# Braiding the threshold searches of two tiles in a sparse-attention block, with scores made four tiles ahead

## Chip, cores and metric

The kernel runs on one Trainium2 chip, on all 8 of its cores. Each core takes one element of the batch through the whole block, and the cores exchange nothing. The metric is device time in microseconds of the slowest core. A core has these engines: PE (TensorE, matrix products, with PEld for its weight loads), DVE (VectorE), ACT (ScalarE), POOL (GpSimd) and SP (SyncE). They run side by side, each through its own queue in order, and wait for one another by semaphores.

## What is computed

For each batch element 16 meta tokens are set ahead of 2048 tokens (T = 2064), and one layer is run: a sparse attention and a multi-scale pooling, gated and added to the stream, and then a mixture of 32 experts. The change lies in the sparse attention. A small indexer scores all keys for each query, the 256 best admissible keys are kept, and the attention runs over them:

```python
admissible = key_chunk[None, :] <= qc[:, None]
rel = jax.nn.relu(jnp.einsum('bqhd,bsd->bqhs', qi, ik))
score = jnp.einsum('bqhs,bqh->bqs', rel, qw)
score = jnp.where(admissible[None], score, -jnp.inf)
_, sel = lax.top_k(score, k_top)
c_sel = jax.vmap(lambda cb, ib: cb[ib])(c, sel)
logits = jnp.einsum('bqhc,bqkc->bqhk', qa, c_sel).astype(jnp.float32) * ATTN_SCALE
p = jax.nn.softmax(logits, axis=-1).astype(c.dtype)
o_lat = jnp.einsum('bqhk,bqkc->bqhc', p, c_sel)
o = jnp.einsum('bqhc,chd->bqhd', o_lat, w_uv)
```

## The kernel before

The kernel goes through the normalisation and the input projections, the pooling, the sparse attention, the gated merge, and the experts; between the stages stand barriers at which all engines and DMAs meet. The attention stage works on 16 query tiles of 128 queries. Tile j sees S = 16 + 128 (j + 1) keys, and the tiles are taken in the order j = 0, 2, 4, ..., 14, 15, 13, ..., 1 (`ordr`). I call the p-th of them tile p (p from 0), so that S is 144, 400, 656, 912, 1168, 1424, 1680, 1936, 2064, 1808, 1552, 1296, 1040, 784, 528, 272.

No gather is used for the selection. The kernel finds for each query a threshold that 256 scores exceed, and turns it into an additive mask over the keys. For one tile there are these steps:

- **Scores** (`score_units`): POOL builds diagonal matrices of the head weights (L803); for each chunk of up to 512 keys and each pair of heads PE multiplies (L815), ACT applies the relu (L820), PE sums the heads (L830), and ACT copies the finished chunk to a float32 score row (L787).
- **Search** (`select_steps`), all on DVE: `init` takes the largest absolute score (L947), adds the bias of the last block (L950) and prepares the step widths (L953). Then 16 halvings follow, each of three instructions: count the scores above the middle (L966, which the trace shows as two rows, the pass and the read of its accumulator), compare the count with 256 and choose the step (L970), move the middle (L974). `fin` gives the threshold (L980) and writes the mask row `mb` (L983).
- **Masks** (`mask_units`): PE transposes `mb` in groups of four blocks (L922), and DVE copies each group out (L928, L935).
- **Queries** (`query_units`): projection (L862), absorption into the latent space (L877), the absolute value on DVE (L883), and a bound on the logits (L893 on PE, its maximum L897 and then L902, L904 on DVE) that the exponentials use.
- **Attention** (`attend_logits`, `attend_values`): for each of two halves of the heads and each block of keys, PE makes the logits and adds the mask by a product with the identity (L1006, L1007), ACT takes the exponential (L1010), and PE accumulates values and sums (L1024, L1025). At the end of a half ACT makes the reciprocals (L1032, L1034), POOL scales (L1036), and after the second half PE projects the values (L1049, L1050; `values_out`).

The main loop runs over periods p = -3 to 15. A period emits the attention of tile p blended with masks and queries of tile p+1 and scores of tile p+3, and spreads the search of tile p+2 over its length. So each period holds one whole search, and `mb`, the search's small columns `bis` and two score rows are enough. Within a period the mask groups stand first:

```python
cq = mask_units(p + 1) + query_units(p + 1)
sc_u = score_units(p + 3)
pick = select_steps(p + 2)
```

The helper that records an operation works out its waits from the buffers that it names. Every instruction that needs an earlier result waits on a semaphore, also where the earlier one ran on the same engine; only PE is exempt. POOL's queue also carries, all along the stage, 96 DMAs that convert the experts' weights to bfloat16 in DRAM, and at its start the loads of the merge's weights `w_ba` and `w_bp`. After the stage a barrier follows, then the loads of the merge (`w_in`, L121).

## Time and profile before

| | us |
|---|---|
| median of 3 runs | 1594.75 |
| lowest and highest run | 1588.33, 1602.79 |
| the profiled execution | 1590.17 |
| its span, first to last instruction of the slowest core | 1588.6 |
| spans of the 8 cores | 1551.5 to 1588.6 |

The profile is that of the slowest core (core 7). It gives the busy time of each engine, the same in 40 equal slices, the chain of work that ended last, and groups of instructions by line; behind it stands the trace, from which instructions in order of time, waits and busy times of any stretch can be read. Busy time counts neither the gaps in which an engine waits for a semaphore nor the wait instructions themselves. PEclk is the TensorE clock that was granted, as a share of 2.4 GHz.

### The profile page before, as it was taken

Reading aid. Unit: us, or ns where it says so; the run is one execution under the profiler, and the core shown is the slowest. Engines: PE = TensorE matmul, PEld = TensorE weight load, DVE = VectorE, ACT = ScalarE, POOL = GpSimd, SP = SyncE. Lnnn points to the kernel's source line nnn. Section 1 sums busy time; section 2 is a strip of 40 time slices with the busy share of each in tenths; the row PEclk is TensorE's granted clock in tenths of the full one; section 3 lists DMA queues with packets and bytes.
Section 4 is the critical chain, followed back from the end, with each engine's and each line's share of the span. In section 5 each row is a group of like instructions: output and inputs, shape, how many; then the busy total and the mean of one; then the engine's idle time right before and its main releaser. Section 6 shows DMA issues by size and latency. Waiting matters only on the chain.

```text
span 1588.6 us, 23058 instructions; the slowest of 8 cores (1551.5 to 1588.6 us)
## 1 busy us (share of the span) xinstructions
PE 1086.4 (68%) x6598; PEld 553.0 (35%) x6598; DVE 902.3 (57%) x1778; ACT 729.2 (46%) x1363; POOL 288.4 (18%) x305
## 2 busy tenths in 40 slices
PE   2588557678679788888876899969444777778000
PEld 1444223233233233333333344424334454554000
DVE  3434678888898888777872234323472222223176
ACT  5634345667568587677665222213312333323122
POOL 2043411112112112122111000000004333342000
PEclk9999567889889898999998899989656999999555
DMA  9301923574765767766640822035523888896593
GB/s 192 98 1 28 114 39 53 80 91 59 82 83 68 90 89 84 94 82 88 89 59 1 106 27 27 1 84 160 168 89 121 275 274 299 274 299 222 178 304 154
DMA packets 76322, 187.73 MB, mean 118 GB/s; under 512 B 18792, under 2 KB 30568, under 8 KB 72096
## 3 DMA queue, kind: packets, MB, share of 16 engines
q0 software_dynamic: 51264, 87.55, 36.3%
q1 hardware_dynamic: 22624, 90.25, 18.3%
q10 hardware_dynamic: 2304, 8.39, 1.3%
q8 instruction: 59, 0.97, 0.2%
q14 instruction: 71, 0.58, 0.1%
HBM read 223.33 MB, written 88.08 MB: 196 GB/s over the span
## 4 chain that ended last, share of the span: by engine, by line
PE 40%; DVE 28%; issue 10%; DMA 8%; ACT 6%; another core or an unknown queue 3%; POOL 1%; DVEq 1%; SPq 1%; ACTq 0%; POOLq 0%
DVE R L966 16%; PE ps L1180 7%; PE ps L1525 5%; PE ps L1549 4%; PE ps L1255 3%; DMA R<-x 3%; DMA R<-y_rows 3%; DVE R L970 2%; DVE R L974 2%; PE ps L621 2%; PE ps L1006 2%; PE ps L1024 2%; PE ps L1172 2%; PE ps L1164 2%
## 5 line engine op out<-in xcount | busy, mean ns | idle before, releaser
L966 DVE TENSOR_SCALAR_CACHE_REDUCE R<-R 128x400 bf16<-128x400 f32 (+14 forms) x240 | 342.1, 1425 | 17.7 <-DVE R L974 0.5
L1010 ACT ACTIVATE R<-ps,R 128x512 bf16<-128x512 f32 x304 | 209.7, 695 | 128.4 <-PE ps L1007 117.1
L820 ACT ACTIVATE R<-ps 128x400 bf16<-128x400 f32 (+14 forms) x352 | 158.7, 509 | 69.5 <-PE ps L815 67.1
L1036 POOL TENSOR_TENSOR R<-R 128x512 bf16<-128x512 f32 x32 | 41.0, 1283 | 570.8 <-ACT R L1034 484.3
L1006 PE MATMUL ps<-R 128*128 128x512 bf16 x304 | 126.0, 414 | 18.1 <-DVE R L897 16.3
L1024 PE MATMUL ps<-R 128*128 128x512 bf16 x304 | 126.2, 415 | 9.3 <-ACT R L1032 8.9
L1007 PE MATMUL ps<-R 128*128 128x512 bf16 x304 | 126.2, 415 | 0.0
L1025 PE MATMUL ps<-R 128*128 128x512 bf16 x304 | 125.2, 412 | 0.0
L1180 PE MATMUL ps<-R 128*128 128x512 bf16 x512 | 118.0, 384 | 5.6 <-DMA R<-w_in 5.6
L830 PE MATMUL ps<-R 128*128 128x400 bf16 (+14 forms) x352 | 103.0, 371 | 7.3 <-ACT R L787 2.4
L1525 PE MATMUL ps<-R 128*128 128x192 bf16 x1024 | 93.0, 251 | 0.8 <-issue 0.8
L1525 PEld LDWEIGHTS ps<-R 128*128 128x128 bf16 x1024 | 85.4, 100 | 15.8 <-issue 15.4
L1549 PE MATMUL ps<-R 128*128 128x512 bf16 (+1 forms) x256 | 82.6, 439 | 11.5 <-ACT R L1558 9.5
L815 PE MATMUL ps<-R 32*128 32x400 bf16 (+14 forms) x352 | 70.1, 378 | 29.6 <-DVE R L897 26.1
L1532 DVE TENSOR_TENSOR R<-R,ps 128x384 bf16<-128x384 f32 x32 | 17.7, 554 | 110.0 <-remote 58.4
L974 DVE SCALAR_TENSOR_TENSOR R<-R 128x1 f32<-128x1 f32 x240 | 60.2, 251 | 28.3 <-DVE R L970 1.1
L129 POOL DMA_INDIRECT y_rows<-R x48 | 47.6, 993 | 156.3 <-DVE R L1561 73.0
L1499 PE MATMUL ps<-R 128*128 128x128 bf16 x384 | 32.2, 239 | 63.3 <-ACT R L1507 47.7
L1192 DVE TENSOR_TENSOR R<-R,ps 128x512 f32<-128x512 f32 x32 | 22.0, 687 | 94.1 <-ACT R L1188 61.7
L1180 PEld LDWEIGHTS ps<-R 128*128 128x128 bf16 x512 | 50.4, 99 | 68.6 <-issue 9.7
L1255 PE MATMUL ps<-R 128*128 128x512 bf16 x256 | 57.1, 386 | 15.6 <-DVE R L1260 13.1
L1561 DVE COPY R<-ps 128x512 f32<-128x512 f32 x64 | 44.1, 690 | 41.6 <-PE ps L1549 40.0
(205 smaller groups left out, 1822.2 us busy)
## 6 DMA issues: line engine op xcount, KB each, us to landing
R<-expert_bf SPq DMA_DIRECT2D x32, 1024.0 KB, 5.0
R<-x SPq DMA_DIRECT2D x32, 512.0 KB, 4.5
expert_bf<-w_eg POOLq DMA_DIRECT2D x32, 512.0 KB, 10.3
expert_bf<-w_eu POOLq DMA_DIRECT2D x32, 512.0 KB
expert_bf<-w_ed POOLq DMA_DIRECT2D x32, 512.0 KB
R<-expert_bf SPq DMA_DIRECT2D x32, 512.0 KB, 5.5
R<-y_rows SPq DMA_DIRECT2D x16, 1024.0 KB, 8.8
out<-R ACTq DMA_DIRECT2D x16, 512.0 KB, 2.7
```

Source lines behind the costliest of these rows:

```text
L820: pg.op('act', lambda e, bx=bx, ri=ri: e.activation(out=rbuf[ri][:, 0:n], in_=banks[bx][:, 0:n], func=AF.Relu), reads=[PB[bx]], writes=[B( ...
L830: pg.op('pe', lambda e, h=h, ri=ri: e.matmul(banks[PSS][:, 0:n], lhsT=dg[:, h, :], rhs=rbuf[ri][:, 0:n], start=(h == 0), stop=(h == 7)), r ...
L966: pg.op('dve', lambda e: e.tensor_scalar(out=junkbf[:, 0:S], in0=sc[:, 0:S], scalar1=mids[:, n_ - 1:n_], scalar2=None, op0=ALU.is_ge, op1= ...
L1006: e.matmul(banks[bl][:, 0:512], lhsT=cnT[:, kc0:kc0 + 128], rhs=qrhs, start=True, stop=False)
L1007: return e.matmul(banks[bl][:, 0:512], lhsT=ident_bf, rhs=mrow, start=False, stop=True)
L1010: pg.op('act', lambda e: e.activation(out=pT[pi], in_=banks[bl][:, 0:512], func=AF.Exp, scale=ATTN_SCALE, bias=negsh[:, par:par + 1]), rea ...
L1024: e.matmul(banks[bO][:, 0:512], lhsT=ckeys[:, i, 0:128], rhs=pT[pi], start=first, stop=last_)
L1025: return e.matmul(banks[bS][:, 0:512], lhsT=ones_bf, rhs=pT[pi], start=first, stop=last_)
L1180: last = e.matmul(banks[bk][:, 0:512], lhsT=wt[:, kc, n4 * 128:(n4 + 1) * 128], rhs=uT[:, kc, c0:c0 + 512], start=(kc == 0), stop=(kc == K ...
L1255: last = e.matmul(banks[bk][:, 0:512], lhsT=mergedT[:, nn, 128 * j:128 * (j + 1)], rhs=w_out[:, nn, 512 * hh:512 * (hh + 1)], start=(nn == ...
L1525: last = e.matmul(banks[bk][:, CAP * fh:CAP * (fh + 1)], lhsT=w[:, c_:c_ + 128], rhs=xt_[:, kc, :], start=(kc == 0), stop=(kc == KC - 1))
L1549: last = e.matmul(banks[bk][lo:hi_, 0:512], lhsT=hd[:, f, t0:t1_], rhs=w[:, 4096 + 1024 * f + 512 * hh:4096 + 1024 * f + 512 * (hh + 1)], ...
```

## The change

- The search of a tile is cut into two halves of 8 rounds. Period p runs the second half of tile p+2 and the first half of tile p+3, and a new function `braid` interleaves them: count, count, then the two compares and the two moves. The small columns exist twice (`bis2`), and buffers are tracked column by column.
- Scores are made 4 tiles ahead, in three score rows in place of two. The third lies where `w_ba` had been loaded, so `w_ba` and `w_bp` are loaded at the start of period 14, on POOL's queue as before. The loop starts at p = -4.
- The mask groups stand after the first four of the seven query units.
- `values_out` is emitted four attention steps later (fewer for the last tile).
- The last item of a period's search is held back to the period's end.

```diff
-        bis = carve('R2', F32, [P, 4 * (NIT + 2)])
+        bis2 = [carve('R2', F32, [P, 4 * (NIT + 2)]) for _ in range(2)]
...
-            pg.dma('pool', w_ba, wba_d.rearrange("(m p) n -> p m n", p=128),
-                   writes=[B('w_ba'), B('gbc', 0), B('gbc', 1)])
-            pg.dma('pool', w_bp, wbp_d.rearrange("(m p) n -> p m n", p=128),
-                   writes=[B('w_bp'), B('xt', 0), B('xt', 1)])
...
-        score2 = [score, carve('R2', F32, [P, T])]
+        score3 = [score, carve('R2', F32, [P, T]), carve_at('R0', off_idle, F32, [P, T])]
...
-            def halve(n_):
+            def count(n_):
                 pg.op('dve', lambda e: e.tensor_scalar(
                     out=junkbf[:, 0:S], in0=sc[:, 0:S], scalar1=mids[:, n_ - 1:n_], scalar2=None,
                     op0=ALU.is_ge, op1=ALU.add, accum_out=cnts[:, n_ - 1:n_]),
-                    reads=scb + [B('mid', n_ - 1)], writes=[B('junkbf'), B('cnt', n_)])
+                    reads=scb + [MID[n_ - 1]], writes=[B('junkbf'), CNT[n_]])
+
+            def weigh(n_):
                 pg.op('dve', lambda e: e.scalar_tensor_tensor(
                     out=dds[:, n_ - 1:n_], in0=cnts[:, n_ - 1:n_], scalar=KTOP - 0.5, in1=Wc[:, n_ - 1:n_],
...
+            def move(n_):
                 pg.op('dve', lambda e: e.scalar_tensor_tensor(
                     out=mids[:, n_:n_ + 1], in0=dds[:, n_ - 1:n_], scalar=Wc[:, n_:n_ + 1], in1=mids[:, n_ - 1:n_],
...
-            return [init] + [lambda n_=n_: halve(n_) for n_ in range(1, NIT + 1)] + [fin]
+            rounds = [[lambda n_=n_: count(n_), lambda n_=n_: weigh(n_), lambda n_=n_: move(n_)] for n_ in range(1, NIT + 1)]
+            return [[init] + rounds[:NIT // 2], rounds[NIT // 2:] + [fin]]
+
+        def braid(old, new):
+            out = []
+            a = list(old)
+            b = list(new)
+            while a or b:
+                x = a.pop(0) if a else None
+                y = b.pop(0) if b else None
+                both = [u for u in (x, y) if u is not None]
+                solo = [u for u in both if not isinstance(u, list)]
+                trip = [u for u in both if isinstance(u, list)]
+                out += solo
+                if trip:
+                    out += [u[0] for u in trip]
+                    out.append(lambda trip=trip: [f() for k in (1, 2) for f in [u[k] for u in trip]])
+            return out
...
-        for p in range(-3, NT):
+        for p in range(-4, NT):
             steps = []
+            if p == NT - 2:
+                pg.dma('pool', w_ba, wba_d.rearrange("(m p) n -> p m n", p=128),
+                       writes=[B('w_ba')] + [B('score', 2, c) for c in range(5)])
+                pg.dma('pool', w_bp, wbp_d.rearrange("(m p) n -> p m n", p=128),
+                       writes=[B('w_bp')] + [B('score', 2, c) for c in range(5)])
...
-            cq = mask_units(p + 1) + query_units(p + 1) if 0 <= p + 1 < NT else []
-            sc_u = score_units(p + 3) if p + 3 < NT else []
+            qu = query_units(p + 1) if 0 <= p + 1 < NT else []
+            mu = mask_units(p + 1) if 0 <= p + 1 < NT else []
+            cq = qu[:4] + mu + qu[4:]
+            sc_u = score_units(p + 4) if 0 <= p + 4 < NT else []
...
-            pick = select_steps(p + 2) if 0 <= p + 2 < NT else []
+            pick = braid(select_steps(p + 2)[1] if 0 <= p + 2 < NT else [],
+                         select_steps(p + 3)[0] if 0 <= p + 3 < NT else [])
...
                         if q == 1:
-                            late = [lambda pp=pp: values_out(pp)]
+                            late.append((min(4, ordr[min(pp + 1, NT - 1)] + 1), lambda pp=pp: values_out(pp)))
                 acc += w
                 spend(w)
-                upto = int(round(len(pick) * acc / tot))
+                upto = min(int(round(len(pick) * acc / tot)), max(len(pick) - 1, 0))
```

The first place is DVE's queue inside period 3, where the kernel before searches tile 5 (S = 1424). Its rounds stand there one behind the other; the two 128x1 rows of a round are L970 (compare) and L974 (move), and each waits for the row ahead of it.

```order
L966 TENSOR_SCALAR R<-R 128x1424 [waits sem_dve]
L970 SCALAR_TENSOR_TENSOR R<-R 128x1 [waits sem_dve]
L974 SCALAR_TENSOR_TENSOR R<-R 128x1 [waits sem_dve]
L883 SCALAR_TENSOR_TENSOR R<-R 128x512 [waits sem_act]
L966 TENSOR_SCALAR R<-R 128x1424 [waits sem_dve]
```

In the changed kernel the same stretch holds tile 5 (second half) and tile 6 (first half, S = 1680). L959 is the count there, L965 the compare, L970 the move, L874 the absolute value of the queries.

```order
L959 TENSOR_SCALAR R<-R 128x1424 [waits sem_dve]
L959 TENSOR_SCALAR R<-R 128x1680 [waits sem_dve]
L965 SCALAR_TENSOR_TENSOR R<-R 128x1
L965 SCALAR_TENSOR_TENSOR R<-R 128x1 [waits sem_dve]
L970 SCALAR_TENSOR_TENSOR R<-R 128x1 [waits sem_dve] x2
L874 SCALAR_TENSOR_TENSOR R<-R 128x512 [waits sem_act]
L959 TENSOR_SCALAR R<-R 128x1424 [waits sem_dve]
```

Two rounds have moved into one another: behind each count or small row now stands one of the other tile. One of the six rows has no wait left; the second count has one, since both counts write the same scratch row.

The second place is PE's queue at the start of period 4. Before, the first mask group of tile 5 (L922) follows the last attention steps of period 3 and one logits-and-values step ahead of everything else:

```order
L1024 MATMUL ps<-R 128x512 [waits sem_act]
L1025 MATMUL ps<-R 128x512
L922 MATMUL ps<-R 128x128 [waits sem_dve]
L922 MATMUL ps<-R 128x128 x3
L1006 MATMUL ps<-R 128x512
L1007 MATMUL ps<-R 128x512
L1049 MATMUL ps<-R 128x128 [waits sem_pool]
```

In the changed kernel a query projection (L853) stands at that place; L1018, L1019, L1036 and L1037 are the attention products, L806 and L821 the scores.

```order
L1036 MATMUL ps<-R 128x512 [waits sem_act]
L1037 MATMUL ps<-R 128x512
L853 MATMUL ps<-R 128x128 x16
L1018 MATMUL ps<-R 128x512
L1019 MATMUL ps<-R 128x512
L1036 MATMUL ps<-R 128x512 [waits sem_act]
L1037 MATMUL ps<-R 128x512
L806 MATMUL ps<-R 128x416 x2
```

The first mask group (L913) has moved some 60 rows back in PE's queue, behind both projections and both absorptions, and the value projection of the tile before (L1061, L1062) some 25 rows.

On POOL's queue the two weight loads now stand behind the scaling of the second half of tile 13 (L1036 before, L1048 now) and ahead of the four scalings of tiles 14 and 15 and the merge's loads. As the diff shows, both loads name the same score row, so the second waits for the first.

## Rows read from the trace of the kernel before

**Rows 1.** The page's fourth part: the chain that ended last, by line, shares of the span.
```profile
DVE R L966 16%; PE ps L1180 7%; PE ps L1525 5%; PE ps L1549 4%; PE ps L1255 3%; DMA R<-x 3%; DMA R<-y_rows 3%; DVE R L970 2%; DVE R L974 2%; PE ps L621 2%; PE ps L1006 2%; PE ps L1024 2%; PE ps L1172 2%; PE ps L1164 2%
```
**Rows 2.** DVE's timeline (start, length, instruction, idle before): where the stretches end.
```profile
171.55 0.30 DVE L947 TENSOR_REDUCE R<-R 128x1 f32<-128x144 f32 x1
...
595.64 2.53 DVE L980 TENSOR_TENSOR R<-R 128x1 f32<-128x1 f32 x1
...
840.36 0.16 DVE L980 TENSOR_TENSOR R<-R 128x1 f32<-128x1 f32 x1
```
**Rows 3.** Three stretches: length, busy us PE, PEld, DVE, ACT, POOL; clock, DMA share.
```profile
171.50:595.60 424.10, 309.64 (x1671) 129.28 (x1667) 362.76 (x724) 271.03 (x527) 72.78 (x83) 0.82 0.61 77
595.60:840.40 244.80, 198.93 (x1146) 92.41 (x1146) 192.74 (x481) 165.86 (x307) 45.95 (x53) 0.91 0.64 80
840.40:871.50 31.10, 20.12 (x135) 10.70 (x135) 4.16 (x10) 19.90 (x34) 6.31 (x5) 0.90 0.00 1
```
**Rows 4.** Waits from 163 to 870 us: who for whom, total, times, longest.
```profile
PE ps L922 <- DVE R L983: 45.9, 11, 7.1
...
DVE R L928 <- PE ps L922: 24.4, 15, 5.3
```
**Rows 5.** The same view from 595.6 to 840.4 us.
```profile
DVE R L928 <- PE ps L922: 15.3, 5, 5.3
```
**Rows 6.** DVE's timeline inside period 6, two rounds of tile 8.
```profile
506.64 2.36 DVE L966 TENSOR_SCALAR_CACHE_REDUCE R<-R 128x2064 bf16<-128x2064 f32 x1
508.93 0.08 DVE L966 DVE_READ_ACCUMULATOR R<-R 128x1 f32 x1
509.12 0.16 DVE L970 SCALAR_TENSOR_TENSOR R<-R 128x1 f32<-128x1 f32 x1
509.39 0.22 DVE L974 SCALAR_TENSOR_TENSOR R<-R 128x1 f32<-128x1 f32 x1
509.74 2.36 DVE L966 TENSOR_SCALAR_CACHE_REDUCE R<-R 128x2064 bf16<-128x2064 f32 x1
...
512.48 0.22 DVE L974 SCALAR_TENSOR_TENSOR R<-R 128x1 f32<-128x1 f32 x1
512.62 0.68 DVE L883 SCALAR_TENSOR_TENSOR R<-R 128x512 bf16<-128x512 bf16 x1
513.22 2.35 DVE L966 TENSOR_SCALAR_CACHE_REDUCE R<-R 128x2064 bf16<-128x2064 f32 x1
```
**Rows 7.** DVE's groups by line and shape: count, busy us, mean ns, idle before.
```profile
L966 DVE TENSOR_SCALAR_CACHE_REDUCE R<-R 128x1552 bf16<-128x1552 f32 x16 | 29.2, 1824 | 1.0
L883 DVE SCALAR_TENSOR_TENSOR R<-R 128x512 bf16<-128x512 bf16 x32 | 23.6, 737 | 10.3 <-ACT R L787 10.3
L897 DVE TENSOR_REDUCE R<-ps 128x1 f32<-128x512 f32 x32 | 21.7, 684 | 1.2 <-PE ps L893 1.2
L935 DVE COPY R<-ps 128x512 bf16<-128x512 bf16 x18 | 7.6, 420 | 3.5 <-PE ps L922 3.5
```
**Rows 8.** PE's timeline: products in mid-stream and behind a wait, and a value projection.
```profile
501.08 0.38 PE L1007 MATMUL ps<-R 128*128 128x512 bf16 x1
...
523.50 0.59 PE L893 MATMUL ps<-R 128*128 128x128 bf16 x4 [5.99 <-DVE R L897]
523.88 0.63 PE L1006 MATMUL ps<-R 128*128 128x512 bf16 x1
...
859.74 0.22 PE L1049 MATMUL ps<-R 128*128 128x128 bf16 x1 [3.23 <-POOL R L1036]
```
**Rows 9.** POOL's timeline at the end of the stage.
```profile
841.28 1.25 POOL L1036 TENSOR_TENSOR R<-R 128x512 bf16<-128x512 f32 x1 [11.58 <-ACT R L1034]
...
872.50 0.95 POOL L121 DMA_DIRECT2D R<-w_in  x1 [2.82 <-ACT R L787]
```
**Rows 10.** DMA issues: KB and us from issue to landing.
```profile
R<-w_bp POOLq DMA_DIRECT2D x1, 1024.0 KB, 17.9
```

More of the change, by code:

```diff
@@ L768, in build @@
         ckb = [B('ckeys', c) for c in range(17)] + [B('ckeys_ones')]
-        mids = bis[:, 0:NIT + 2]
-        cnts = bis[:, NIT + 2:2 * (NIT + 2)]
-        dds = bis[:, 2 * (NIT + 2):3 * (NIT + 2)]
-        Wc = bis[:, 3 * (NIT + 2):4 * (NIT + 2)]
         assert cursor['R3'] <= W_Q_OFF, cursor['R3']
-        score2 = [score, carve('R2', F32, [P, T])]
+        score3 = [score, carve('R2', F32, [P, T]), carve_at('R0', off_idle, F32, [P, T])]
         negsh = carve('R2', F32, [P, 8])
@@ L795, in scbufs @@
         def scbufs(p):
-            return [B('score', p % 2, c) for c in range(len(chunks_of(ordr[p])))]
+            return [B('score', p % 3, c) for c in range(len(chunks_of(ordr[p])))]
         def score_units(p):
             j, par = ordr[p], p % 2
-            sc, dg = score2[par], diag2[par]
+            sc, dg = score3[p % 3], diag2[par]
             def make_diag():
@@ L833, in gather_heads @@
                 if pair == 3:
-                    act_copy(sc[:, c0:c1], banks[PSS][:, 0:n], [PB[PSS]], [B('score', par, ch)])
+                    act_copy(sc[:, c0:c1], banks[PSS][:, 0:n], [PB[PSS]], [B('score', p % 3, ch)])
             items = [(ch, c0, c1, pair) for ch, (c0, c1) in enumerate(chunks_of(j)) for pair in range(4)]
@@ L941, in select_steps @@
             S = 16 + 128 * (j + 1)
-            sc = score2[par]
+            sc = score3[p % 3]
             scb = scbufs(p)
+            mids, cnts, dds, Wc = [bis2[par][:, q * (NIT + 2):(q + 1) * (NIT + 2)] for q in range(4)]
+            MID, CNT, DD, WC = [[B(nm, par, n_) for n_ in range(NIT + 2)] for nm in ('mid', 'cnt', 'dd', 'Wc')]
             def init():
@@ L954, in init @@
                                                        op0=ALU.mult, op1=ALU.add),
-                      reads=Rb + [B('pow2')], writes=[B('Wc')])
-                pg.op('dve', lambda e: e.memset(mids[:, 0:1], 0.0), writes=[B('mid', 0)])
+                      reads=Rb + [B('pow2')], writes=[WC[0]])
+                pg.op('dve', lambda e: e.memset(mids[:, 0:1], 0.0), writes=[MID[0]])
             def short():
                 pg.op('dve', lambda e: e.tensor_reduce(out=cnts[:, 0:1], in_=Wc[:, 1:NIT + 1], axis=AX.X, op=ALU.add),
-                      reads=[B('Wc')], writes=[B('cnt', 1)])
+                      reads=[WC[0]], writes=[CNT[1]])
                 pg.op('dve', lambda e: e.tensor_scalar(out=mids[:, NIT:NIT + 1], in0=cnts[:, 0:1], scalar1=-1.0,
                                                        scalar2=None, op0=ALU.mult),
-                      reads=[B('cnt', 1)], writes=[B('mid', NIT)])
-            def halve(n_):
+                      reads=[CNT[1]], writes=[MID[NIT]])
+            def count(n_):
                 pg.op('dve', lambda e: e.tensor_scalar(
@@ L973, in halve @@
-                    reads=[B('cnt', n_), B('Wc')], writes=[B('dd', n_)])
+                    op0=ALU.is_ge, op1=ALU.mult), reads=[CNT[n_], WC[0]], writes=[DD[n_]])
+            def move(n_):
                 pg.op('dve', lambda e: e.scalar_tensor_tensor(
                     out=mids[:, n_:n_ + 1], in0=dds[:, n_ - 1:n_], scalar=Wc[:, n_:n_ + 1], in1=mids[:, n_ - 1:n_],
-                    op0=ALU.subtract, op1=ALU.add),
-                    reads=[B('dd', n_), B('Wc'), B('mid', n_ - 1)], writes=[B('mid', n_)])
+                    op0=ALU.subtract, op1=ALU.add), reads=[DD[n_], WC[0], MID[n_ - 1]], writes=[MID[n_]])
@@ L979, in fin @@
             def fin():
-                pg.op('dve', lambda e: e.tensor_tensor(out=thr[:, 0:1], in0=mids[:, NIT:NIT + 1], in1=Wc[:, NIT:NIT + 1],
-                                                       op=ALU.subtract),
-                      reads=[B('mid', NIT), B('Wc')], writes=[B('thr')])
-                pg.op('dve', lambda e: e.tensor_scalar(out=mb[:, 0:S], in0=sc[:, 0:S], scalar1=thr[:, 0:1],
+                pg.op('dve', lambda e: e.tensor_tensor(out=thr[:, par:par + 1], in0=mids[:, NIT:NIT + 1],
+                                                       in1=Wc[:, NIT:NIT + 1], op=ALU.subtract),
+                      reads=[MID[NIT], WC[0]], writes=[B('thr', par)])
@@ L984, in fin @@
+                pg.op('dve', lambda e: e.tensor_scalar(out=mb[:, 0:S], in0=sc[:, 0:S], scalar1=thr[:, par:par + 1],
                                                        scalar2=NEG, op0=ALU.is_lt, op1=ALU.mult),
-                      reads=scb + [B('thr')], writes=[B('mb')])
+                      reads=scb + [B('thr', par)], writes=[B('mb')])
             if S <= KTOP:
-                return [init, short, fin]
-            return [init] + [lambda n_=n_: halve(n_) for n_ in range(1, NIT + 1)] + [fin]
+                return [[init], [short, fin]]
@@ L1106, in build @@
                     attend_logits(what + LEAD)
-                    for f in late:
-                        f()
-                    late = []
+                    late = [(n - 1, f) for n, f in late]
+                    while late and late[0][0] <= 0:
+                        late.pop(0)[1]()
                     if attend_values(what):
@@ L1122, in build @@
                 f()
-        for f in late:
+        for _, f in late:
             f()
```

1 line of the change is left out of this document (removed).

## The prediction

> **What bounds the kernel now.** I read the chain of waits first. Its largest line by far is L966, the counting pass of the threshold search on DVE, with 16% of the span, and L970 and L974, the two small steps behind each count, add 2% each [rows 1]. No other stage has a DVE line there, so the change can pay only in the attention stage. I cut that stage by DVE's own timeline: it begins at 171.5 us with the first `init`, period 7 ends at 595.6 and period 13 at 840.4 with a threshold (L980) [rows 2], and the merge's loads start at 872.5 [rows 9]. In the first stretch (424.1 us) DVE is busy 362.8 us and PE 309.6; in the second (244.8 us) PE is busy 198.9 and DVE 192.7 [rows 3]. Busy time leaves DVE's semaphore gaps out, so DVE fills nearly all of the first stretch; in the second both do. The table of waits says how they meet: PE waits 45.9 us in all, up to 7.1 at a time, for the mask row (L983) before its first transposes, and DVE then waits 24.4 us for those transposes [rows 4], of which 15.3 lie in the second stretch [rows 5].
>
> **The braid.** One round at S = 2064 takes 3.10 us from count to count (506.64 to 509.74): 2.29 to the accumulator read, 0.19 to the compare, 0.27 to the move, 0.35 to the next count [rows 6]. So 0.74 us of each round beyond the 2.36 us pass is chain. What an instruction without a wait costs stands in the next round: 0.14 us after the move, where the waiting count comes 0.35 after it [rows 6]. I lay a braided pair out with these spacings. First count at 0; its read at 2.29; second count at 2.48 (it waits for the first, 0.19); its read at 4.77; first compare at once, 4.84; second compare 0.19 behind its read, 4.96; first move 0.27 behind its compare, 5.11; second move 5.25; next count 0.35 behind the first move, 5.46. Two rounds take 6.20 now, so a pair saves 0.74. From below: if no two of the small rows overlap, the pair's chain is 0.19 + 0.08 + 0.16 + 0.16 + 0.22 + 0.35 = 1.16 us against 1.62 (3.10 less 2.29, doubled), a saving of 0.46; from above, without the wait of the second count, 0.9. A loss would need a count that gets longer for its neighbour, and the counts read one row each, as before. I take 0.74, since it uses measured spacings alone. Periods -1 to 12 hold seven pairs each, 98 in all (their first and last rounds run singly, because `init` and `fin` shift the halves): 98 x 0.74 = 72.5 us of DVE time.
>
> The Trainium skill speaks against this. Its page "VectorE: DVE Perf Modes", section "The DRAIN you can't avoid", says that the pipe has to empty after every operation and that chaining without semaphores saves nothing. By that a pair saves 0, and the sum is that of the rival "no overlap at all" below. The trace disagrees for the step just shown, 0.14 against 0.35 us [rows 6], but no braided stretch is in it.
>
> **What the gaps covered.** Other work on DVE hides in the chain today. A 0.68 us L883 lengthens its round to 3.48, by 0.38 [rows 6]; between two counts it would cost its 0.60 spacing less the 0.11 that the second count waits beyond the read's own 0.08, 0.49. There are 32 each of L883 and L897 [rows 7], so 64 x 0.11 = 7 us. By the code 28 mask copies stand between rounds (each tile's first group stands at the head of a period); a 512-wide one lasts 0.42 [rows 7], I add 0.2 each, 6 us (0 to 12). Together +13.
>
> **Moves.** Half a search is done one period earlier, so the first stretch gains the first half of tile 10 (S = 1552): 8 rounds of 1.82 + 0.74 [rows 6, 7] and an `init`, one more pass over the row and small steps, which I estimate at 2.4, together 23 us, and the second stretch loses it. The later masks take DVE's wait at each period's head away: behind `fin` the next counts follow. The tile's query projections cover PE there. I count 24.4 in full as gone where DVE leads (9.1 first, 15.3 second) [rows 4, 5]; what is late next is PE itself.
>
> **First stretch**, bound by DVE: 63 pairs x 0.74 = 46.6 off, 8 on for lost cover, 23 on for the shift, 9.1 off: 424.1 - 24.7 = 399.4. I take 401. With 0.46 a pair it is 418; with 0.9 and the cover free, 382, but PE, though busy for 309.6 us, still waits for DVE at the bounds, so I stop at 392.
>
> **Second stretch.** DVE: 35 pairs x 0.74 = 25.9 off, 5 on, 23 off, 15.3 off: 244.8 - 59 = 186. That is below PE's 198.9 busy us [rows 3], so PE takes over as the bound here. I take 200: PE's present busy time with hardly any wait. It could fall to 186, as PE's clock (0.91 now) rises and a little score work (tile 11's) moves out; it could stay at 222 if half of PE's 45.9 idle us (244.8 - 198.9) remains. So here the braid's own 25.9 is worth only some 12.
>
> **End.** From 840.4 to the end (31.1 us) DVE works 4.2 us [rows 3]. PE's value projection waits 3.23 us for POOL's scaling at 859.74 [rows 8]; emitted later, it finds it done. The last one can't be moved, so 3 off: 28. The weights `w_ba` and `w_bp` now load here. In the old place they were issued together and the second landed after 17.9 us [rows 10]; now the second waits for the first, and POOL's queue waits with it. Issued behind the scaling at 841.3, with 31 us to the merge's loads at 872.5 [rows 9], some 20 us fit, and the scaling 11 us later is next in the queue, about when the first load has landed. I cost it at nothing, up to +12 if the conversions still fill the DMA queues.
>
> **Sum.** First stretch -23, second -45, end -3: -71 us of the profiled execution's 1590.2 (span 1588.6), 1519. The median of the runs shown lies 4.6 us higher, and the prediction is for that: 1594.75 - 71 = 1524.
>
> **Rivals.**
> - *PE and DVE stay coupled.* Half of the first stretch's gain (412) and half of PE's idle time in the second (222) are lost to mutual waits: -12 - 23 - 3 = -38, 1557. For it: PE meets DVE at every mask copy and bound, and now waits there for two counts in a row. Against: five rotating banks give it room. 0.18.
> - *No overlap at all.* Each small step keeps its full spacing, whatever stands beside it, and a pair saves 0. The first stretch becomes 401 + 47 = 448, the second is bound by DVE at 186 + 26 = 212: +24 - 33 - 3 = -12, 1583, no measurable change. The 0.14 us step [rows 6] speaks against it. 0.06. (The page named above says this.)
> - *Everything fits:* 392, 186 and 24: -32 - 59 - 7 = -98, 1497. It needs PE at full clock. 0.10.
> - *Slower by TensorE's clock.* The same product lasts 0.38 us in mid-stream and 0.63 behind a 5.99 us wait [rows 8], that is at 2.4 and at 1.2 GHz. Granted is 0.82 in the first stretch and 0.91 in the second [rows 3]; at full clock PE's work would be 309.6 x 0.82 + 198.9 x 0.91 = 435 us. If waits that are shorter but more frequent kept PE at half clock, it would need 870 us where both stretches take 669 now: some 200 us slower, 1795. The point is a mean clock of 435 / 669 = 0.65; below it the kernel is slower than before. The long waits (for L983 and for L883, L897) are what lets the clock fall, and they shrink, so 0.03.
> - The forecast, with DVE binding first and PE second: 0.63.
>
> The range leaves out most of the 1583 and 1795 cases and the far ends of the others: 1498 to 1562. A difference of 1% (16 us) is about what a measurement of this kernel can tell from no change; faster means below 1579. The forecast, "everything fits" and the coupled case lie there, 0.91, same 0.06, slower 0.03.
>
> **What would show it.** Right: in the changed trace a pair of counts at S = 2064 and 1808 stands some 5.2 us from the next, against 5.9 for two such rounds now; DVE's waits for the transposes fall under 8 us, PE's for the mask row are near zero; the granted clock rises in both stretches; in the second, PE is busy over 90%. Wrong: pair spacings as long as two single rounds (then the rule holds), PE waits of several us at the mask copies or bounds (the coupled case), a clock below 0.8, or a wait for `w_bp` ahead of the merge.

## The result and the profile after

| | before | after |
|---|---|---|
| median of 4 runs, us | 1595.59 | 1496.39 |
| lowest and highest, us | 1588.33, 1602.79 | 1494.01, 1497.07 |
| span of the profiled execution, us | 1588.6 | 1494.3 |

The ratio is 0.9376, with a 95% interval of 0.9332 to 0.942: the changed kernel is 6.2% faster, 99 us by the medians shown. The forecast was 71 us less, 1524; the time lies 28 us below it and 2 below the low end of the range. In ratios disturbed runs are left out, the medians further down hold all runs, and the stretches of values_now and best are those of a core on the die that was not disturbed in their profiled execution; so where two kernels are compared I use the ratio or the stretches.

Where the time went shows the page's line of the chain that ended last, which answers to [rows 1] (the counting pass is now L959, the compare L965, the move L970):

```profile
DVE R L959 11%; PE ps L1200 7%; PE ps L1545 5%; PE ps L1569 4%; PE ps L1275 3%; DMA R<-y_rows 3%; PE ps L1036 2%; PE ps L821 2%; PE ps L621 2%; PE ps L1018 2%; PE ps L1037 2%; PE ps L1019 2%; DMA R<-x 2%; PE ps L1184 2%
```

Count, compare and move were 20% of the span in the chain; the count has 11% left, the other two have gone from the list, and of PE's attention and score lines five now have 2% each (L1036, L821, L1018, L1037, L1019), where two had it. The first two stretches of [rows 3], cut at the same places of the program (first `init` at 170.25 us; the `init` of period 8 at 564.89, which begins the part that [rows 3] began with period 7's last threshold; last threshold at 749.51), with the same columns:

```profile
170.20:564.90 394.70, 316.83 (x1716) 132.03 (x1715) 370.80 (x766) 279.94 (x552) 73.01 (x86) 0.87 0.67 81
564.90:749.50 184.60, 168.73 (x1096) 83.73 (x1097) 167.75 (x443) 152.95 (x281) 42.71 (x50) 1.00 0.78 103
```

The first stretch is 29 us shorter, the second 60, the end as long as before (32.3 us from the last threshold to the merge's first load at 781.84, against 32.1). So the stage accounts for 90 of the 99 us. Outside it nothing was changed, and there cores differ among themselves: the spans of the 8 cores reach from 1465.2 to 1494.3, while every core's stage is alike. The rest of this text reads the stage by its two stretches.

DVE's timeline in a braided period (S = 2064 and 1808), to set against [rows 6]:

```profile
476.76 2.36 DVE L959 TENSOR_SCALAR_CACHE_REDUCE R<-R 128x2064 bf16<-128x2064 f32 x1
479.04 0.08 DVE L959 DVE_READ_ACCUMULATOR R<-R 128x1 f32 x1
479.04 0.69 DVE L874 SCALAR_TENSOR_TENSOR R<-R 128x512 bf16<-128x512 bf16 x1
479.65 2.09 DVE L959 TENSOR_SCALAR_CACHE_REDUCE R<-R 128x1808 bf16<-128x1808 f32 x1
481.66 0.08 DVE L959 DVE_READ_ACCUMULATOR R<-R 128x1 f32 x1
481.66 0.35 DVE L965 SCALAR_TENSOR_TENSOR R<-R 128x1 f32<-128x1 f32 x2
481.96 0.38 DVE L970 SCALAR_TENSOR_TENSOR R<-R 128x1 f32<-128x1 f32 x2
482.31 2.36 DVE L959 TENSOR_SCALAR_CACHE_REDUCE R<-R 128x2064 bf16<-128x2064 f32 x1
...
494.76 2.35 DVE L959 TENSOR_SCALAR_CACHE_REDUCE R<-R 128x2064 bf16<-128x2064 f32 x1
497.04 0.08 DVE L959 DVE_READ_ACCUMULATOR R<-R 128x1 f32 x1
497.25 2.10 DVE L959 TENSOR_SCALAR_CACHE_REDUCE R<-R 128x1808 bf16<-128x1808 f32 x1
...
499.87 0.69 DVE L888 TENSOR_REDUCE R<-ps 128x1 f32<-128x512 f32 x1
```

A pair takes 5.55 us from count to count (476.76 to 482.31) with an absolute value (L874) between its counts, which takes 0.61 there (479.04 to 479.65). Where nothing stands between, the second count starts 0.21 behind the read (497.04 to 497.25). A bare pair is thus 5.55 - 0.61 + 0.21 = 5.15 us. Some of the waits from 163 to 780 us, to set beside [rows 4] (transposes are L913 now, mask copies L919 and L926, scores L806, logits L1018, the bound's product L884, the value projection L1061, the scaling L1048):

```profile
PE ps L806 <- DVE R L926: 15.0, 10, 4.4
PE ps L806 <- DVE R L965: 11.7, 6, 3.5
PE ps L884 <- DVE R L874: 6.5, 1, 6.5
PE ps L913 <- DVE R L926: 5.2, 3, 2.6
PE ps L1018 <- DVE R L926: 4.7, 4, 2.0
PE ps L1061 <- POOL R L1048: 0.3, 1, 0.3
DVE R L919 <- PE ps L1019: 0.2, 1, 0.2
```

PE's 45.9 us for the mask row and DVE's 24.4 us for the transposes are gone; PE's longest remaining wait for a copy is 4.4 us. One row of the kernel before that stood in neither group of the prediction belongs beside the one for L1061: its second stretch, the same view from 595.64 to 840.36.

```profile
PE ps L1049 <- POOL R L1036: 19.5, 6, 3.3
```

There PE waited 19.5 us for POOL's scaling in front of the value projection, six times. The prediction had the single wait of 3.23 us at the stage's end [rows 8] and counted that one.

### The profile page after: what moved, and what is told of

It is laid out like the page before. It is cut to its first block, busy times and chain, and to the rows that moved or that the text cites. A ratio compares the mean times of both kernels' runs of the same rounds, so it can differ in the third digit from the quotient of the medians.

```text
span 1494.3 us, 22890 instructions; the slowest of 8 cores (1465.2 to 1494.3 us)
## 1 busy us (share of the span) xinstructions
PE 1066.5 (71%) x6598; PEld 547.9 (37%) x6598; DVE 882.3 (59%) x1778; ACT 726.4 (49%) x1363; POOL 285.7 (19%) x305
## 3 DMA queue, kind: packets, MB, share of 16 engines
q1 hardware_dynamic: 22624, 90.25, 19.5%
## 4 chain that ended last, share of the span: by engine, by line
PE 44%; DVE 21%; issue 13%; DMA 9%; ACT 7%; another core or an unknown queue 3%; POOL 1%; DVEq 0%; SPq 0%; ACTq 0%; POOLq 0%
DVE R L959 11%; PE ps L1200 7%; PE ps L1545 5%; PE ps L1569 4%; PE ps L1275 3%; DMA R<-y_rows 3%; PE ps L1036 2%; PE ps L821 2%; PE ps L621 2%; PE ps L1018 2%; PE ps L1037 2%; PE ps L1019 2%; DMA R<-x 2%; PE ps L1184 2%
## 5 line engine op out<-in xcount | busy, mean ns | idle before, releaser
L959 DVE TENSOR_SCALAR_CACHE_REDUCE R<-R 128x272 bf16<-128x272 f32 (+14 forms) x240 | 342.1, 1426 | 11.6 <-DVE R L959 0.5
L1036 PE MATMUL ps<-R 128*128 128x512 bf16 x304 | 119.8, 394 | 20.2 <-ACT R L1044 18.9
L1048 POOL TENSOR_TENSOR R<-R 128x512 bf16<-128x512 f32 x32 | 40.5, 1265 | 468.1 <-ACT R L1046 392.1
L1018 PE MATMUL ps<-R 128*128 128x512 bf16 x304 | 120.9, 398 | 8.5 <-DVE R L926 4.7
L821 PE MATMUL ps<-R 128*128 128x400 bf16 (+14 forms) x352 | 106.6, 381 | 26.3 <-POOL R L794 16.9
L1200 PE MATMUL ps<-R 128*128 128x512 bf16 x512 | 117.6, 383 | 5.3 <-DMA R<-w_in 5.3
L1019 PE MATMUL ps<-R 128*128 128x512 bf16 x304 | 120.4, 396 | 0.0
L1037 PE MATMUL ps<-R 128*128 128x512 bf16 x304 | 120.1, 395 | 0.0
L806 PE MATMUL ps<-R 32*128 32x400 bf16 (+14 forms) x352 | 71.6, 373 | 29.7 <-DVE R L926 15.0
L1578 ACT COPY R<-ps 128x512 f32<-128x512 f32 x64 | 37.3, 583 | 63.4 <-PE ps L1569 61.0
L1275 PE MATMUL ps<-R 128*128 128x512 bf16 x256 | 58.5, 393 | 8.9 <-DVE R L1280 6.3
```

The costliest lines, as they stand in the source:

```text
L821: pg.op('pe', lambda e, h=h, ri=ri: e.matmul(banks[PSS][:, 0:n], lhsT=dg[:, h, :], rhs=rbuf[ri][:, 0:n], start=(h == 0), stop=(h == 7)), r ...
L959: pg.op('dve', lambda e: e.tensor_scalar(out=junkbf[:, 0:S], in0=sc[:, 0:S], scalar1=mids[:, n_ - 1:n_], scalar2=None, op0=ALU.is_ge, op1= ...
L1018: e.matmul(banks[bl][:, 0:512], lhsT=cnT[:, kc0:kc0 + 128], rhs=qrhs, start=True, stop=False)
L1019: return e.matmul(banks[bl][:, 0:512], lhsT=ident_bf, rhs=mrow, start=False, stop=True)
L1036: e.matmul(banks[bO][:, 0:512], lhsT=ckeys[:, i, 0:128], rhs=pT[pi], start=first, stop=last_)
L1037: return e.matmul(banks[bS][:, 0:512], lhsT=ones_bf, rhs=pT[pi], start=first, stop=last_)
```

## The experiments

My theory after reading both traces: DVE sets the pace of both stretches, and the braid gives most. The rival to be tested was that PE had taken the second stretch over, so that the two moves gave what PE had waited there. Of each kernel I give the median, the ratio to the kernel before on the same chip, and the two stretches, cut as above.

| kernel | median, us | ratio (95%) | first + second stretch, us |
|---|---|---|---|
| before | 1595.59 | 1 | 424.1 + 244.8 = 668.9 |
| after | 1496.39 | 0.9376 (0.9332 to 0.942) | 394.7 + 184.6 = 579.3 |
| in_sequence | 1588.09 | 0.9915 (0.986 to 0.997) | 474.9 + 188.6 = 663.5 |
| rounds_alternate | 1546.06 | 0.9675 (0.955 to 0.98) | 420.6 + 198.6 = 619.2 |
| masks_first | 1497.84 | 0.9371 (0.9282 to 0.946) | 388.3 + 195.1 = 583.4 |
| values_now | 1529.54 | 0.9559 (0.9456 to 0.9662) | 391.8 + 204.5 = 596.3 |
| before_masks_later | 1574.11 | 0.9876 (0.9814 to 0.9938) | 413.8 + 238.2 = 652.0 |
| before_values_later | 1580.79 | 0.9904 (0.9863 to 0.9946) | 421.8 + 238.0 = 659.8 |
| loads_apart | 1497.12 | 0.9364 (0.9309 to 0.942) | 392.9 + 184.9 = 577.8 |
| abs_on_act | 1502.21 | 0.9317 (0.9264 to 0.937) | 386.8 + 183.4 = 570.1 |
| two_scratch | 1495.58 | 0.9356 (0.9311 to 0.9402) | 391.3 + 180.6 = 571.9 |
| best | 1488.7 | 0.9237 (0.9171 to 0.9302) | 377.1 + 179.7 = 556.8 |
| after_again | 1505.32 | 0.9425 (0.9368 to 0.9482) | 395.5 + 183.7 = 579.3 |
| no_scaling | 1481.72 | 0.9246 (0.9149 to 0.9343) | 380.2 + 183.0 = 563.1 |

The changed kernel, run in two sessions, differs by 0.5% of the time before, and its two stretches add up to 579.3 us both times on the slowest core (576.5 to 579.9 on all cores). A few us are therefore read from the stretches.

**in_sequence.** The half searches of a period run one behind the other; everything else is as in the changed kernel.

```diff
-            a = list(old)
-            b = list(new)
-            while a or b:
...
+            for u in list(old) + list(new):
+                out.append((lambda u=u: [f() for f in u]) if isinstance(u, list) else u)
```

> The changed kernel with the two half searches of a period one behind the other instead of braided; all else as changed. My theory: DVE's chain leads in both stretches of the stage, and the second stretch (periods 8 to 13) did not stay on PE's busy time because that time shrinks with the clock. Then undoing the braid costs 98 pairs x 0.74 = 72 us less some 10 us of side work that hides in the gaps again: 58 to 65 us, about 1557, with some 40 of it in the first stretch and 20 or more in the second, where PE's clock falls back below 0.95. Rival: in the second stretch PE led and the gain came from the masks and the value projection; then only the first stretch loses, some 40 us, about 1537.

The older tile's mask row is now written in mid-period, ahead of some transposes of the tile before it, which so read the next tile's row: that part of the computation is changed, the amount of work is not. Its first stretch holds the older half of period 8 as well (the `init` of tile 11 stands behind it here), so I compare the sums: 663.5 against 579.3, 84 us more. In its trace a count at S = 2064 stands 3.09 us from the next (507.95 to 511.04), as in [rows 6].

```profile
507.95 2.36 DVE L959 TENSOR_SCALAR_CACHE_REDUCE R<-R 128x2064 bf16<-128x2064 f32 x1
...
511.04 2.36 DVE L959 TENSOR_SCALAR_CACHE_REDUCE R<-R 128x2064 bf16<-128x2064 f32 x1
```

By this run the braid carries nearly the whole gain: with every other edit in place the stage is 5 us shorter than before. It is more than the 58 to 65 expected. But the run undoes more than the spacings: PE waits 25.8 us for the mask row again, which is written at another time here. So 84 us is not a clean price of the braid; how much of the excess comes from that wait was not tried.

**rounds_alternate.** Whole rounds of the two tiles in turn (count, compare, move of one, then of the other).

```diff
-                    out += [u[0] for u in trip]
-                    out.append(lambda trip=trip: [f() for k in (1, 2) for f in [u[k] for u in trip]])
+                    out += [lambda u=u: [f() for f in u] for u in trip]
```

> The changed kernel with whole rounds of the two tiles in turn (count, compare, move of one, then of the other) instead of count, count, compares, moves. A count behind the other tile's move needs no wait, so a round should take 2.29 + 0.19 + 0.27 + 0.14 = 2.89 us at S = 2064 against 3.10 alone and 2.73 braided. By the measured spacings this keeps 0.42 of a pair's 0.74 us: 98 x 0.32 = 31 us, less up to 5 for side work, slower than the changed kernel, about 1524. If small steps overlap no neighbour unless both chains stand side by side, the loss is that of the searches in sequence, about 60 us.

The sum is 40 us over the changed kernel's, nearer to the theory's 31 than to 60. (The time, by the ratios, is 48 over it, but with an interval of some 20 us either way it cannot tell the two apart.) DVE's timeline of this kernel shows what alternation saves alone:

```profile
517.15 2.35 DVE L959 TENSOR_SCALAR_CACHE_REDUCE R<-R 128x2064 bf16<-128x2064 f32 x1
519.43 0.08 DVE L959 DVE_READ_ACCUMULATOR R<-R 128x1 f32 x1
519.62 0.16 DVE L965 SCALAR_TENSOR_TENSOR R<-R 128x1 f32<-128x1 f32 x1
519.89 0.22 DVE L970 SCALAR_TENSOR_TENSOR R<-R 128x1 f32<-128x1 f32 x1
520.03 2.09 DVE L959 TENSOR_SCALAR_CACHE_REDUCE R<-R 128x1808 bf16<-128x1808 f32 x1
```

The other tile's count follows the move after 0.14 us where the own one followed after 0.35 [rows 6]: 2.88 us a round, 0.21 less than 3.09. Two rounds are then some 0.42 shorter. The braid saves 0.75: in the changed kernel a pair at S = 1040 and 784 with nothing between its rows takes 3.04 us from count to count, and the single rounds of in_sequence take 2.03 and 1.76. By 98 pairs that is 41 and 74 us; the sums fell by 44 (in_sequence to this) and by 84 (to the changed kernel).

**masks_first** and **values_now**: one move of the changed kernel undone in each.

```diff
-            cq = qu[:4] + mu + qu[4:]
+            cq = mu + qu
```

> The changed kernel with the mask groups back at the head of a period. My theory: the threshold is now ready before the period's last round, so PE finds the mask row done and DVE waits little for the transposes; 0 to 8 us slower. Rival, as my sum had it: the place of the masks was worth DVE's 24 us of waiting; then 20 us or more slower, with DVE's waits for the transposes back near 20 us.

```diff
-                            late.append((min(4, ordr[min(pp + 1, NT - 1)] + 1), lambda pp=pp: values_out(pp)))
+                            late.append((1, lambda pp=pp: values_out(pp)))
```

> The changed kernel with the value projection back one attention step after its tile ends, so that PE waits some 3.2 us for POOL's scaling at each of 15 ends. My theory: DVE leads, PE's waits lie beside it, though they may lower its clock: 0 to 6 us slower. Rival: PE leads in the second stretch, then six of these waits cost there in full, some 20 us slower.

The stretches of masks_first, then those of values_now (core 4), then PE's wait in the second stretch of values_now:

```profile
169.22:557.53 388.31, 308.17 (x1716) 127.70 (x1715) 364.37 (x764) 279.54 (x552) 72.77 (x85) 0.89 0.69 84
557.53:752.67 195.14, 173.22 (x1098) 84.48 (x1098) 166.28 (x443) 153.29 (x281) 42.51 (x50) 0.98 0.76 95
```

```profile
169.84:561.63 391.79, 309.06 (x1716) 129.78 (x1715) 367.85 (x763) 280.42 (x551) 72.78 (x85) 0.88 0.71 82
561.63:766.15 204.52, 177.38 (x1096) 89.34 (x1097) 166.94 (x444) 153.54 (x281) 42.76 (x50) 0.95 0.75 92
```

```profile
PE ps L1061 <- POOL R L1048: 20.7, 6, 4.1
```

Moving the masks back makes the first stretch 6 us shorter and the second 10 longer, in sum 4 (the sums of its eight cores are 580.0 to 584.0): as expected, worth next to nothing beside the braid. Moving the value projection back leaves the first stretch as it is and makes the second 20 us longer. Its six waits total 20.7 us, the clock there falls from 1.00 to 0.95, DVE's busy time is what it was. My expectation (0 to 6 us) falls, the rival's (some 20) holds: the second stretch is PE's, and beside the braid this one line is worth a third of the 60 us that the stretch gained.

**before_masks_later** and **before_values_later**: the same moves alone, in the kernel before (diffs as above, turned round).

> The kernel before, with one part of the change alone: the mask groups stand behind the first four of the seven query units. In the kernel before DVE waits 24.4 us for the first transposes (15.3 of them in the second stretch), and PE 45.9 us for the mask row. Theory (DVE leads in both stretches before the change): the 24.4 us of DVE's waits go in full, 15 to 24 us faster. Rival (the wait is slack: with it gone DVE waits elsewhere, as putting the groups back at the head of the period in the changed kernel cost nothing): 0 to 8 us.

> The kernel before, with one part of the change alone: the value projection is emitted up to four attention steps after the end of a tile. In the kernel before PE waits 19.5 us in the second stretch (six times up to 3.3) for POOL's scaling in front of this projection. Theory (before the change DVE sets the pace of both stretches: 192.7 us busy in the second, plus about 0.6 us of gaps in each of some 96 rounds): the waits go, but DVE's work does not, so 0 to 6 us faster. Rival (PE led the second stretch before the change as well): the second stretch shrinks by 12 to 20 us and the time with it.

```profile
171.14:584.92 413.78, 305.56 (x1668) 128.67 (x1668) 362.59 (x725) 269.85 (x527) 73.28 (x83) 0.84 0.62 79
584.92:823.17 238.25, 192.90 (x1164) 92.82 (x1164) 199.16 (x481) 166.03 (x307) 46.10 (x53) 0.95 0.59 83
```

```profile
173.39:595.15 421.76, 310.48 (x1670) 128.73 (x1669) 363.74 (x727) 270.21 (x527) 73.39 (x84) 0.83 0.54 77
595.15:833.15 238.00, 193.67 (x1144) 90.18 (x1144) 196.32 (x480) 164.79 (x307) 46.09 (x53) 0.93 0.58 83
```

The masks give 17 us (10 in the first stretch, 7 in the second), inside the theory's 15 to 24; the values 9 (2 and 7), between the two expectations. The moves differ in worth by where they stand: the masks are worth 17 us while DVE waits for the transposes, and 4 beside the braid; the values are worth 7 in the second stretch while DVE fills it, and 20 once DVE has got faster.

**loads_apart**, and with it **abs_on_act** and **two_scratch**, built on it.

```diff
+            if p == NT - 3:
+                pg.dma('pool', w_bp, wbp_d.rearrange("(m p) n -> p m n", p=128),
+                       writes=[B('w_bp'), B('score', 2, 4)])
...
```

> The changed kernel with w_bp loaded at the start of period 13 and w_ba at the start of period 14, in place of both at period 14, where POOL's queue waits 9.6 us for the first before it issues the second. Theory (this wait holds the scaling behind it in the queue, and PE the last 3.5 us for it): the wait is gone from the trace and the stretch behind the last threshold (32 us) is 2 to 4 us shorter, so the time is 0 to 4 us lower. Rival (the stretch ends with something else): no change.

```diff
+                if p < 11:
+                    pg.op('act', lambda e: e.activation(out=absq[:, 4 * half:4 * half + 4, :], in_=qh, func=AF.Abs),
...
```

> The kernel loads_apart with the absolute value of the query (512 columns, 32 times, 0.60 us of DVE's row each) done by ACT for the first eleven tiles. ACT is busy 280 of 395 us in the first stretch. Theory (DVE alone leads the first stretch): it is 18 x 0.4 to 18 x 0.6 = 7 to 11 us shorter there, about nothing in the second; 7 to 11 us faster than loads_apart. Rival (ACT's or PE's share of the first stretch counts as much as DVE's): no faster, or up to 6 us slower as ACT's exponentials come later.

```diff
-                    out=junkbf[:, 0:S], in0=sc[:, 0:S], scalar1=mids[:, n_ - 1:n_], scalar2=None,
+                    out=junk2[1 - par][:, 0:S], in0=sc[:, 0:S], scalar1=mids[:, n_ - 1:n_], scalar2=None,
...
```

> The kernel loads_apart with a second scratch row for the output that the count discards, so that the second count of a pair needs not wait for the first. In the changed kernel it starts 0.20 us behind the first one's accumulator read, of which the read itself lasts 0.08. Theory (the 0.11 to 0.12 us between them are the semaphore wait): a pair at S = 2064 and 1808 falls from 5.17 to some 5.06 us, the 63 pairs of the first stretch give 7 us, the second stretch nothing; 4 to 8 us faster than loads_apart. Rival (a count after a count cannot start earlier in any case): pair and time as they were, within 2 us in the first stretch.

At the end of the stage POOL's timeline of the changed kernel, then of loads_apart:

```profile
753.56 0.83 POOL L121 DMA_DIRECT2D R<-w_ba  x1
763.97 0.75 POOL L121 DMA_DIRECT2D R<-w_bp  x1 [9.58 <-DMA R<-w_ba]
764.73 1.27 POOL L1048 TENSOR_TENSOR R<-R 128x512 bf16<-128x512 f32 x1
```

```profile
750.17 0.82 POOL L121 DMA_DIRECT2D R<-w_ba  x1
756.48 1.26 POOL L1048 TENSOR_TENSOR R<-R 128x512 bf16<-128x512 f32 x1 [5.50 <-ACT R L1046]
...
774.78 0.95 POOL L121 DMA_DIRECT2D R<-w_in  x1 [2.38 <-ACT R L778]
```

The wait of 9.58 us is gone and the end takes 28.8 us (745.94 to 774.78) in place of 32.3, the 2 to 4 us that were expected; the time itself cannot show so little. With abs_on_act the first stretch loses 6 us, a little under the theory's 7 to 11, and the second, where nothing was expected, 1.5 on the slowest core and 3 on most of the others. With two_scratch the pair is shorter by more than expected, as DVE's timeline shows:

```profile
492.87 2.36 DVE L960 TENSOR_SCALAR_CACHE_REDUCE R<-R 128x2064 bf16<-128x2064 f32 x1
495.15 0.09 DVE L960 DVE_READ_ACCUMULATOR R<-R 128x1 f32 x1
495.15 2.09 DVE L960 TENSOR_SCALAR_CACHE_REDUCE R<-R 128x1808 bf16<-128x1808 f32 x1
...
497.77 0.69 DVE L889 TENSOR_REDUCE R<-ps 128x1 f32<-128x512 f32 x1
```

From count to the bound behind the moves it is 4.90 us (492.87 to 497.77) against 5.11 above (494.76 to 499.87): the whole 0.21 between read and second count was the wait. Beside loads_apart the stretches are 1.6 and 4.3 us shorter on the slowest core and 5.6 and 4.5 on core 7: the size is as expected, but the second stretch gained too, which I had put at nothing. So PE's lead there is not clean; where DVE's 4 us come in was not tried. Of 63 x 0.21 = 13 us the first stretch shows less than half, and why is open.

**best** and **after_again**: two_scratch with the absolute value on ACT and the masks at the head of the first eight periods.

```diff
-            cq = qu[:4] + mu + qu[4:]
+            cq = mu + qu if p < 8 else qu[:4] + mu + qu[4:]
```

> Three edits that the runs point to, on top of two_scratch: the absolute value on ACT for the first eleven tiles (6 us in the first stretch, 3 in the second, in the run abs_on_act), and the mask groups at the head of the period again, but only in the first eight periods, where DVE leads (2 to 5 us shorter there in the run masks_first, 5 to 7 longer in the second). Theory (the first stretch is DVE's and the gains add): first stretch 375 to 383 us, second 180 to 184, the time 12 to 20 us below the changed kernel's. Rival (with less to do on DVE, PE and ACT take over in the first stretch too): first stretch no shorter than the 386 of abs_on_act.

> The changed kernel once more, unaltered, on the same chip as the two kernels beside it, so that small differences from it can be read. Expected by every theory: the time of its first measurement within 0.5%, first stretch 393 to 395 us, second 184 to 185.

The stretches (of core 2) are 377.1 and 179.7 us, 17.6 and 4.9 below the changed kernel's, as the theory had it. The ratio, 0.9237 against 0.9425 for the changed kernel beside it, is 2% lower, and the intervals do not meet: this version beats the changed kernel. By the ratios that is some 30 us, more than the 12 to 20 expected and more than the 22.5 of the stretches; where the rest lies was not traced.

**no_scaling**: POOL's 32 scalings left out.

```diff
-            pg.op('pool', lambda e: e.tensor_tensor(
-                out=olatT_t[:, 4 * q:4 * q + 4, :], in0=ocp.rearrange("p (a b) -> p a b", a=4),
...
```

> The changed kernel without POOL's 32 scalings of the attention output by the reciprocal sums: ACT's copy writes the unscaled output in their place, so the division by the softmax sums is left out of what is computed; POOL keeps its 16 diagonal builds and its DMA issues. In the changed kernel 15 compares and moves of the search last 0.80 to 2.36 us in place of 0.16 or 0.22, and each of them ends within 0.1 us of the end of a tensor-tensor operation on POOL, 12 times the scaling (13.1 us in all), three times the diagonal build. Theory (the two-input step on DVE is held while POOL works on two inputs): the overlong rows beside the scaling disappear, those beside the diagonal build stay (up to 16 of them at most), and the two stretches together are 8 to 13 us shorter. Rival (the long rows come from something else, such as fetching instructions, and the meeting is chance): some 10 to 18 overlong rows as before, stretches within 3 us.

```profile
171.22:551.39 380.17, 305.52 (x1716) 127.61 (x1715) 356.70 (x764) 279.57 (x551) 65.85 (x83) 0.88 0.81 99
551.39:734.34 182.95, 169.46 (x1096) 84.81 (x1096) 153.59 (x444) 153.11 (x281) 20.02 (x29) 0.99 0.67 84
```

DVE is busy 14 us less in each stretch. The first is 14.5 us shorter, the second only 1.7: a plain sign that DVE leads the one, and that most of DVE's time in the other lies beside PE's. What it says of DVE and POOL stands in the last section.

## Why the prediction was right and wrong

- **The braid's price.** A pair was to stand 5.2 us from the next; it stands 5.15, and 0.75 was saved where 0.74 was forecast. For 98 pairs that is 74 us, beside the 72.5 counted; the stage lost 84 without the braid (in_sequence), the mask-row waits of that run included. Two single rounds, 3.09 and 2.83 us in in_sequence, would have left the pair at 5.92. That is what the rule would give by which the prediction argued against itself: the Trainium skill, "VectorE: DVE Perf Modes", section "The DRAIN you can't avoid", says that chaining without semaphores saves nothing. The traces disagree with it for these instructions: 0.14 us against 0.35 after a move in rounds_alternate, and a second count at the read's start (495.15 us) once its wait was gone in two_scratch. The section leaves room for that, as it adds that a next operation which is not held starts earlier.
- **First stretch,** forecast 401, measured 394.7. Bound by DVE, as said: abs_on_act and no_scaling took work off DVE and it shrank. Another DVE instruction between two counts costs 0.61 - 0.21 = 0.40, not 0.49; behind the moves it costs more. The cause of the 6 us beyond the forecast stays open. Overlong small rows, of the kind that the last section tells of, fell from 14 (18.4 us) to 7 (7.5 us) in this stretch; but two steps of `init` that are held in the same way (L943 and L946, L950 and L953 before) rose from 8.9 to 23.4 us in it. All of them together did not fall, so they do not explain the gain; the prediction had no term for them.
- **Second stretch,** forecast 200, measured 184.6: this is the step that failed. "I take 200: PE's present busy time with hardly any wait." Two things were wrong in it. PE's busy time was taken as fixed, but it was 198.9 us at a granted clock of 0.91, with 50 more products; at 1.00 the same engine is busy 168.7. I had named the rise of the clock and kept it for a rival. And the move of the value projection was costed at 3 us, from the one wait at the stage's end, while six such waits, 19.5 us, stood in this stretch. Once PE led, they were worth their length: values_now puts this one line back and has 204.5 us, close to my 200. DVE's own sum for this stretch, 186, lies close to 184.6 too, but no_scaling takes 14 us off DVE there and the stretch loses 1.7. Smaller reliefs of DVE (abs_on_act, two_scratch) gave 1.5 to 4.3 us, so PE does not lead in every part of it. Of the 28 us between forecast and median 15 come from this stretch and 6 from the first, and the end took 3 back. The remaining 10 lie outside the stage, where nothing was changed and no cause is shown; after_again, with a stage as long, has a ratio that is 8 us higher. With 200 us in the second stretch the time would have been 1512, and without those 10 it would have been 1506; either lies inside the range.
- **Masks.** DVE's waits for the transposes went from 24.4 to 0.2 us and PE's for the mask row to none, as said. The price was too high, since DVE's waits were counted in full: alone they gave 17 (before_masks_later), where PE then waits 68.4 us in all for the copies of the masks (37.8 + 18.0 + 10.1 + 2.5), and beside the braid 4.
- **End,** forecast 3 us shorter, measured as long as before (32.3 against 32.1 to the merge's first load). The scaling behind the loads was to find the first load landed; POOL waited 9.58 us for it. The weights cost some 3.5 us (loads_apart), within the 0 to 12 given, but not the nothing that was taken.
- **The checks.** Pair 5.15; DVE's waits under 8; the clock up from 0.82 to 0.87 and from 0.91 to 1.00; PE busy 168.73 of 184.6, 91%. All came as named.
- **The rivals.** "Everything fits" (392, 186, 24) had both stretches nearly right and needed just what the trace shows, PE at full clock in the second. Of the coupled case the sign came and the price did not: PE waits 24.9 us for the mask copies (15.0 + 5.2 + 4.7, 4.4 at most), 21.7 of them in the first stretch, where DVE leads anyway, and 6.5 us once before a bound, for an absolute value; both stretches still came out below the forecast. The clock did not fall.

## What to carry to other kernels

When an edit takes the leading engine's time down, the busy time of the next engine is no floor: it was taken at the clock granted then (198.9 us at 0.91 here, 168.7 at 1.00 for nearly the same work), and the waits that were slack until then turn into time. So before naming the new bound, list all the waits of the engine that is about to lead, in that stretch, and ask of each small edit which of them it removes. And two independent chains of small dependent steps on one engine are worth braiding instruction by instruction: of 0.75 us a pair, taking whole rounds in turn gave 0.42.

## What the runs showed that was not expected

In the kernel before 18 of the small compares, moves and thresholds of the stage last 0.77 to 2.53 us in place of 0.16 or 0.22, 24.4 us in all; in the changed kernel 15 rows, some of two steps, 18.2 us. Each of the 33 ends within 0.15 us of the end of a two-input operation on POOL. Three cases of the changed kernel, first DVE's timeline, then POOL's; the first is the bias step of `init` (L943), which lasts 0.29 us at its shortest:

```profile
465.19 2.70 DVE L943 TENSOR_TENSOR R<-R 128x128 f32<-128x128 f32 x1
...
493.11 1.01 DVE L965 SCALAR_TENSOR_TENSOR R<-R 128x1 f32<-128x1 f32 x2
...
685.60 2.36 DVE L970 SCALAR_TENSOR_TENSOR R<-R 128x1 f32<-128x1 f32 x1
```

```profile
465.81 1.91 POOL L794 TENSOR_TENSOR R<-R 128x1024 bf16<-128x1024 f32 x1
...
492.77 1.26 POOL L1048 TENSOR_TENSOR R<-R 128x512 bf16<-128x512 f32 x1 [22.77 <-PE ps L913]
...
686.02 1.91 POOL L794 TENSOR_TENSOR R<-R 128x1024 bf16<-128x1024 f32 x1
```

POOL's ends are at 467.72, 494.03 and 687.93, DVE's at 467.89, 494.12 and 687.96. Without the scaling (no_scaling) four overlong rows are left, every one beside a diagonal build, and DVE's busy time falls by 28 us, more than the 13 us of the twelve rows. Most of it is two steps of `init`, the bias (L943) and the step widths behind it (L946), 16 times each: together they last 12.1 us in the kernel before, 31.9 in the changed one (20.9 in after_again) and 10.3 without the scaling. Small rows and `init` steps together are 36.5 us before and 50.1 in the changed kernel, so the new order on DVE meets POOL's work rather more than the old one. The Trainium skill, "SBUF — State Buffer", section "Who interferes with whom", says that a DVE instruction with two SBUF inputs contends with a GpSimd instruction that reads SBUF. The runs agree, with 4 rows against 15. So an idle-looking POOL (busy 19% of the span) costs this stage up to 16 us (579.3 - 563.1), 14.5 of them in the stretch that DVE leads; the run also takes the scaling out of the path from ACT to PE, and that part was not told apart.
